# Feed forward's up projection as seven block products (Strassen), its squares through DRAM, the down projection afterwards in four blocks

## The diff under test

The up projection is written as a 2 x 2 block product: weights a11, a12, a21, a22 are quarters of 128 outputs by 512 inputs (two old tiles make one block n of 16), the operand's blocks y11, y12, y21, y22 are 512 features by 512 tokens. Seven products replace eight: their operand factors (y22, y11, y11+y22, y12-y22, y21-y11, y12+y11, y21+y22, in this order of i) are formed once, split once and kept through the stage (`FH`, `FL`); their weight factors are formed in every block: DVE adds quarters (`up_sum`, for i = 0, 1, 2, 5, 6), ACT makes high parts (`up_hi`), POOL low parts (`up_lo`). Each product has 4 x 3 matmuls. ACT copies the first three products out of PSUM (`kept`), DVE forms the four outputs from them and the other four products, with relu and rN; ACT squares them; SP stores them in DRAM (`D_f`, [32, 128, 1024]). There is one place for the raw weights of a block: `up_load` of the next waits for the last weight sum. After the up projection, the down projection runs over four blocks of 1024 hidden features, 8 tiles of K = 8 each; their operand is loaded from `D_f` (`down_load`), its high part made by ACT, its low part by DVE (first block) or POOL. `w_ada` is loaded once per tile and reduced in tiles 2 to 23 of the down projection. The diff, cut:

```diff
-    for f in range(9):
-        tiles += [(I["w_ff1"][4 * f + j], 8) for j in range(4)] if f < 8 else []
-        tiles += [(I["w_ff2"][8 * (f - 1) + m], 4) for m in range(8)] if f else []
+    tiles += [(I["w_ff2"][t], 8) for t in range(32)]
...
-            w_load(e, N_OUT + m + 3)
+            if m < 5:
+                w_load(e, N_OUT + m + 3)
+            if m == 6:
+                up_load(e, 0)
...
-                next_hi(e, br_act, "wo", "ff", "g_mlp", m, h)
+                block_hi(e, m, h)
                 sum_sq_act(e, br_act, "wo", m, h)
+                if m >= 4 and h == 1:
+                    factor_hi(e, 2, m - 4)
+                if m == 7 and h == 0:
+                    up_hi(e, 0, 0)
+                    up_hi(e, 0, 1)
...
+    UH = [quarter(WH, 0), quarter(WH, 1), quarter(WH, 2), quarter(WH, 3), quarter(WRr, 0), quarter(aqr, 2), quarter(aqr, 0)]
+    UL = [quarter(WL, 0), quarter(WL, 1), quarter(WL, 2), quarter(WL, 3), quarter(WRr, 1), quarter(aqr, 3), quarter(aqr, 1)]
+    US = [quarter(WLf, 0), quarter(WLf, 1), quarter(WLf, 2), a11, a22, quarter(aq2, 3), quarter(aq2, 1)]
+    UP_SUM = {0: (a11, a12, ALU.add), 1: (a21, a22, ALU.add), 2: (a11, a22, ALU.add), 5: (a21, a11, ALU.subtract),
+              6: (a12, a22, ALU.subtract)}
...
+    UP_OUT = ((0, 1), (1, 0), (1, 1), (0, 0))
+    def up_slot(n, b):
+        return (h_last[b], 7 + b) if n == 15 else (h_slots[(4 * n + b) % 7], (4 * n + b) % 7)
...
+    def up_load(e, n):
+        for t in range(2):
+            if n == 0:
+                e.wait_ge(*on("w_lo", (97, 99)[t]))
+            else:
+                e.wait_ge(*on("up.sum", n - 1, 6))
+                e.wait_ge(*on("up.lo", n - 1, 3 + t))
+            e.dma_start(WR[:, (1 - t) * 1024:(2 - t) * 1024], I["w_ff1"][2 * n + t]).then_inc(*d_up[t].up("up.raw", n, t))
...
+    def up_sum(e, n, i):
+        p, q, op = UP_SUM[i]
+        for t in range(2):
+            e.wait_ge(*on("up.raw", n, t))
+        up_unit_free(e, n, i)
+        e.tensor_tensor(US[i], p, q, op).then_inc(*ff_dve.up("up.sum", n, i))
+    def up_hi(e, n, i):
+        if i in UP_SUM:
+            e.wait_ge(*on("up.sum", n, i))
+        else:
+            e.wait_ge(*on("up.raw", n, i - 3))
+            up_unit_free(e, n, i)
+        e.activation(UH[i], US[i], AF.Copy).then_inc(*ff_act.up("up.hi", n, i))
+    def up_lo(e, n, i):
+        e.wait_ge(*on("up.hi", n, i))
+        e.tensor_tensor(UL[i], US[i], UH[i].bitcast(F32), ALU.subtract).then_inc(*ff_pool.up("up.lo", n, i))
...
+    def factor_sum(e, i, k):
+        to = quarter(FS[i], k)
+        if i == 2:
+            e.wait_ge(*on("ff.y", 1, k))
+            e.wait_ge(*on("ff.y", 0, k))
+            e.tensor_tensor(to, quarter(y11, k), quarter(y22, k), ALU.add).then_inc(*br_dve.up("ff.psum", i, k))
+            return
+        m, h, raw, op = {3: (k, 1, y22, ALU.subtract), 4: (k + 4, 0, y11, ALU.subtract), 5: (k, 1, y11, ALU.add),
+                         6: (k + 4, 0, y22, ALU.add)}[i]
+        e.wait_ge(*on("w_used", 99))
+        e.scalar_tensor_tensor(to, xc(m)[:, half(h)], pr("g_mlp", m), quarter(raw, k), ALU.mult, op).then_inc(
+            *ff_dve.up("ff.psum", i, k))
+    def factor_hi(e, i, k):
+        e.wait_ge(*on("ff.psum", i, k))
+        e.activation(quarter(FH[i], k), quarter(FS[i], k), AF.Copy).then_inc(*(br_act if i == 2 else ff_act).up("ff.phi", i, k))
+    def factor_lo(e, s, i, k):
+        e.wait_ge(*on("ff.phi", i, k))
+        e.tensor_tensor(quarter(FL[i], k), quarter(FS[i], k), quarter(FH[i], k).bitcast(F32), ALU.subtract).then_inc(
+            *s.up("ff.plo", i, k))
...
+    def down_load(e, j):
+        q, k = divmod(j, 8)
+        if q == 0:
...
+            else:
...
+                e.wait_ge(*on("up.free", 15, 3))
+        elif q == 1:
...
+        else:
+            e.wait_ge(*on("w_used", N_FF + 8 * q - 9))
+        for h in range(2):
+            e.wait_ge(*on("h.out", j, h))
+        e.dma_start(DS[q % 2][:, k * T:(k + 1) * T], D_f[j]).then_inc(*d_fin[k].up("h.in", j))
...
     def ff_sp(e):
+        for n in range(16):
+            if n < 15:
+                up_load(e, n + 1)
+            if n:
+                up_store(e, n - 1, 3)
+            if n < 15:
+                for b in range(3):
+                    up_store(e, n, b)
+        for t in (0, 2):
+            e.wait_ge(*on("up.sum", 15, 6))
+            for i in (3, 4):
+                e.wait_ge(*on("up.lo", 15, i))
+            w_load(e, N_FF + t)
+        for k in (2, 3, 0, 1, 4, 5):
+            down_load(e, k)
+        up_store(e, 15, 0)
+        for k in (6, 7):
+            down_load(e, k)
+        e.wait_ge(*on("up.mm", 15, 4))
+        w_load(e, N_FF + 1)
+        for b in range(1, 4):
+            up_store(e, 15, b)
+        for a in range(2):
+            ada_load(e, a)
+        for t in range(32):
+            q, m = divmod(t, 8)
+            for a in ada_of(t):
+                if a + 2 < 48:
+                    ada_load(e, a + 2)
             w_load(e, N_FF + t + 3)
+            if q < 3:
+                down_load(e, 8 * q + 8 + m)
+    def ada_load(e, m):
+        e.wait_ge(*(on("ada.ev", m - 2, 1) if m > 1 else on("ada.bc", 1, 1)))
+        e.dma_start((ac2, acq)[m % 2], I["w_ada"][m]).then_inc(*d_ada[m % 2].up("ada", m))
     def ff_pe_(e):
+        for n in range(16):
+            for i in range(7):
+                bk = up_bank(n, i)
+                e.wait_ge(*on.bank(bk, "up.kept" if i < 3 else "up.free", n, i))
+                e.wait_ge(*on("up.lo", n, i))
+                for k in range(4):
+                    if n == 0:
+                        e.wait_ge(*on("ff.plo", i, k))
+                    whi, wlo = (w[i][:, k * 128:k * 128 + 128] for w in (UH, UL))
+                    xhi, xlo = quarter(FH[i], k), quarter(FL[i], k)
+                    e.matmul(bank[bk][:, :], whi, xhi, start=k == 0, stop=False)
+                    e.matmul(bank[bk][:, :], whi, xlo, start=False, stop=False)
+                    mm = e.matmul(bank[bk][:, :], wlo, xhi, start=False, stop=k == 3)
+                mm.then_inc(*ff_pe.up("up.mm", n, i))
+                if n + i == 0:
+                    norm_pe(e, NORM_FF)
+        for t in range(32):
+            q, m = divmod(t, 8)
...
+    def up_keep(e, n, j):
+        if n == 0:
+            e.wait_ge(*(on("ff.psum", 5, 3) if j == 2 else on("wo.sum")))
+        else:
+            e.wait_ge(*on("up.free", n - 1, (6, 4, 3)[j]))
+        e.wait_ge(*on("up.mm", n, j))
+        e.activation(kept[j], bank[up_bank(n, j)][:, :], AF.Copy).then_inc(*ff_act.up("up.kept", n, j))
+    def up_square(e, n, b):
+        to, _ = up_slot(n, b)
+        e.wait_ge(*on("up.ev", n, b))
+        e.activation(to, to, AF.Square).then_inc(*ff_act.up("up.sq", n, b))
...
     def ff_act_(e):
         A = ff_act
+        for i in (2, 3, 4):
+            up_hi(e, 0, i)
+        for k in range(4):
+            factor_hi(e, 3, k)
+        up_keep(e, 0, 0)
+        for k in range(4):
+            factor_hi(e, 4, k)
+        up_keep(e, 0, 1)
         rstd_act(e, rN, 1024, T, (6, 7), ("ff",))
+        up_hi(e, 0, 5)
+        for k in range(4):
+            factor_hi(e, 5, k)
+        up_hi(e, 0, 6)
+        for k in range(4):
+            factor_hi(e, 6, k)
+        for n in range(16):
+            if n:
+                up_keep(e, n, 0)
+                up_keep(e, n, 1)
+            up_keep(e, n, 2)
+            if n < 15:
+                for i in (0, 1, 2, 3):
+                    up_hi(e, n + 1, i)
+                up_square(e, n, 0)
+                up_hi(e, n + 1, 4)
+                up_square(e, n, 1)
+                up_hi(e, n + 1, 5)
+                up_square(e, n, 2)
+                up_square(e, n, 3)
+                up_hi(e, n + 1, 6)
+        e.wait_ge(*on("up.mm", 15, 1))
+        w_split_hi(e, N_FF)
+        for k in (2, 3, 0, 1):
+            down_hi(e, k)
+        up_square(e, 15, 0)
+        for k in (4, 5):
+            down_hi(e, k)
+        up_square(e, 15, 1)
+        for k in (6, 7):
+            down_hi(e, k)
+        up_square(e, 15, 2)
+        up_square(e, 15, 3)
+        e.wait_ge(*on("up.mm", 15, 3))
+        w_split_hi(e, N_FF + 1)
+        for t in range(32):
+            q, m = divmod(t, 8)
+            w_split_hi(e, N_FF + t + 2)
+            if q < 3:
+                down_hi(e, 8 * q + 8 + m)
+            else:
+                for h in range(2):
+                    if t == 24 and h == 0:
+                        e.wait_ge(*on("w_used", N_FF + 23))
                     next_hi(e, A, "ff", "ple", "g_ple", m, h)
                     sum_sq_act(e, A, "ff", m, h)
+    def up_first_dve(e):
+        V = ff_dve
+        up_sum(e, 0, 2)
+        for k in range(4):
+            factor_sum(e, 3, k)
+            if k:
+                factor_lo(e, V, 3, k - 1)
+        factor_sum(e, 4, 0)
+        factor_lo(e, V, 3, 3)
+        for k in range(1, 4):
+            factor_sum(e, 4, k)
+        up_sum(e, 0, 5)
```

(139 more changed lines are left out.)

182 lines of the change are left out of this document (90 added, 92 removed).

## The computation

```python
        x = x + merged @ w_out[l]
        h2 = rmsnorm(x, g_mlp[l])
        x = x + jnp.square(jax.nn.relu(h2 @ w_ff1[l])) @ w_ff2[l]
        ple_gate = jax.nn.sigmoid(rmsnorm(x, g_ple[l]) @ w_ple_gate[l])
```

## The kernel as it stood

| what | value |
|---|---|
| median of the runs | 3725.55 us |
| the profiled execution's own span | 3725.8 us |
| PE busy | 3503.7 us (94%), 18441 matmuls |
| DVE, ACT, POOL busy | 2167.7, 1530.9, 728.3 us |
| mean granted clock of PE | 0.976 |

### Profiler output for the unedited kernel

The page is one execution under the profiler, slowest core; times in us unless marked ns, Lnnn a source line. Parts: engine busy times, 40 slices in busy tenths (PEclk is TensorE's granted clock), DMA queues, the critical chain, the costliest instruction groups (busy, mean ns, idle before and its releaser), DMA issues. The chain is left out here.

```text
span 3725.8 us, 45897 instructions
## 1 busy us (share of the span) xinstructions
PE 3503.7 (94%) x18441; PEld 2900.5 (78%) x18441; DVE 2167.7 (58%) x2864; ACT 1530.9 (41%) x1905; POOL 728.3 (20%) x330
## 2 busy tenths in 40 slices
PE   6999999999899999999999889999888799999996
PEld 4566777677687778888887667777676799999996
DVE  3334446636357545545425453636655899999996
ACT  3244442234212322222224242343444677777674
POOL 3111111112123212222222111111222111122210
PEclk9999999999999999999999999999899899999998
DMA  3111113143454234444311124131632999999996
GB/s 129 41 46 63 51 63 120 57 144 119 172 182 154 79 119 143 149 147 142 133 43 58 42 85 142 64 114 64 206 115 88 373 382 379 379 380 376 382 381 239
DMA packets 126691, 609.57 MB, mean 164 GB/s; under 512 B 14289, under 2 KB 15705, under 8 KB 101650
## 3 DMA queue, kind: packets, MB, share of 16 engines
q1 hardware_dynamic: 121730, 589.34, 43.2%
q0 software_dynamic: 4608, 16.78, 1.7%
q10 hardware_dynamic: 144, 0.52, 0.0%
HBM read 524.34 MB, written 82.22 MB: 163 GB/s over the span
## 5 line engine op out<-in xcount | busy, mean ns | idle before, releaser
L264 PE MATMUL bank<-XH,WH 128*128 128x512 f32 (+1 forms) x2568 | 1031.5, 402 | 51.2 <-ACT stg L1883 8.6
L266 PE MATMUL bank<-XH,WL 128*128 128x512 f32 (+1 forms) x2568 | 1002.1, 390 | 0.0
L265 PE MATMUL bank<-XL,WH 128*128 128x512 f32 (+1 forms) x2568 | 999.0, 389 | 0.0
L252 POOL TENSOR_TENSOR WL<-WR,WH 128x1024 fp32r<-128x1024 f32 (+1 forms) x249 | 497.8, 1999 | 2178.1 <-ACT WH L244 2178.1
L264 PEld LDWEIGHTS bank<-XH,WH 128*128 128x128 f32 x2568 | 487.4, 190 | 190.4 <-issue 45.9
L265 PEld LDWEIGHTS bank<-XL,WH 128*128 128x128 f32 x2568 | 488.0, 190 | 104.5 <-issue 6.4
L266 PEld LDWEIGHTS bank<-XH,WL 128*128 128x128 f32 x2568 | 487.5, 190 | 104.2
L244 ACT ACTIVATE WH<-WR 128x1024 fp32r<-128x1024 f32 (+1 forms) x249 | 216.3, 869 | 592.2 <-PE bank L266 578.1
L3096 DVE TENSOR_TENSOR EL<-ER,EH 128x2816 fp32r<-128x2816 f32 x120 | 369.1, 3082 | 3.8 <-POOL warm L3339 3.8
L3091 ACT ACTIVATE EH<-ER 128x2816 fp32r<-128x2816 f32 x120 | 306.4, 2562 | 152.4 <-PE bank L3157 90.7
L3155 PE MATMUL bank<-EH,WH 128*128 128x352 f32 x1024 | 336.0, 328 | 1.5 <-DVE WL L3257 1.5
(11 more groups left out here) (524 smaller groups left out, 5045.8 us busy)
## 6 DMA issues: line engine op xcount, KB each, us to landing
ER<-in_wu_dram SPq DMA_DIRECT2D x48, 1408.0 KB, 9.4
ER<-in_wd_dram SPq DMA_DIRECT2D x40, 1408.0 KB, 9.7
aq<-in_w_ada_dram SPq DMA_DIRECT2D x96, 512.0 KB, 3.7
WR<-in_w_in_dram SPq DMA_DIRECT2D x89, 512.0 KB, 4.4
ER<-in_wg_dram SPq DMA_DIRECT2D x32, 1408.0 KB
res<-in_wg_dram SPq DMA_DIRECT2D x16, 1408.0 KB, 8.7
res<-in_wu_dram SPq DMA_DIRECT2D x16, 1408.0 KB, 8.3
WR<-in_wg_dram SPq DMA_DIRECT2D x16, 1408.0 KB, 8.8
```

The lines of the kernel that those rows point to most:

```text
L252: e.tensor_tensor(WL[:, n % 2 * 1024:n % 2 * 1024 + m], raw, hi.bitcast(F32), ALU.subtract).then_inc(*w_lo.up("w_lo", n))
L264: e.matmul(bank[bk][:, 0:b - a], whi, xhi, start=k == 0, stop=False)
L265: e.matmul(bank[bk][:, 0:b - a], whi, xlo, start=False, stop=False)
L266: mm = e.matmul(bank[bk][:, 0:b - a], wlo, xhi, start=False, stop=k == K - 1)
```

## On the chip

The kernel now needs 0.75% more time.

The changed kernel takes 3747.89 us (median of 5 runs, 3744.67 to 3752.26), the kernel before 3722.66 us in the same rounds. The ratio is 1.0075, 95% interval 1.0061 to 1.0088: slower by 25.2 us, clear of the 0.5% band. The profiled execution's span is 3743.7 us against 3725.8. The forecast was 3742 (range 3703 to 3765), with 44% on "within 0.5%", the likeliest outcome, and 41% on "slower", which is what came.

A forecast was written before the change was run, and what follows sets the result against it. PE bounds the kernel before; after the change a serial load-DVE ring of 21.3 us would. Start to 1326, 14 rounds, drain, 31 down tiles and broadcast end at 2021.8, +16.0 on 3725.8: 3742 us, range 3703 to 3765.

The forecast's parts named there:

- Removed work: Up projection: 1344 matmuls instead of 1536, taking 43.9 us from PE; one block is then 19.2 us.
- The round: Up blocks: load 5.4, DVE 11.4 and POOL collisions 4.4 run serially, 21.3 us a block against PE's 19.2.
- DVE's inserts: Up blocks, walked through by product: POOL's subtractions delay DVE operations with two SBUF inputs, 4.4 us a round.
- Rival A: Up phase: the round is hidden and PE sets the pace; 3707 us, with a quicker start 3700; chance 20%.
- the earlier trace rows's alternation: Evidence against A: with work queued on both, DVE and POOL alternate strictly, 1.72 us a pair, costing DVE 1.1.
- B: Up blocks: POOL holds the port for the full 1.30 us, decided from a 21.5 us round on; 3764 us, chance 19%.
- PE's wait: Up phase: PE would stand 2.1 us in front of each block, waiting on POOL's subtraction.
- the loss was hidden: Up phase: a clock fall after PE's stand loses 1.5 us, below the 2.1 us stand, so adds nothing.
- The start: Block 0: port collisions and queue order make PE end it at 1336, 45 us after the start instead of 19.2.
- The change to the down projection: After block 15: first half tile done at 1670.5, 13 us later than PE alone (bounds 8 and 18); second at 1678.
- Costed at nothing: each of the 32 down tiles: Down projection: POOL, ACT, DVE and DMA work fits within 10.97 us a tile, so PE hides it.
- the sum said 16.0: Whole feed forward: its end moves from 2005.85 to 2021.8, +16.0 us on the profiled 3725.8, giving 3742.

The follow-up runs named there:

- sums_first: Against the changed kernel, a block's last two weight sums go ahead of its last two outputs, ACT and SP reordered to match: 3714.8 us, ratio to before 0.9984.
- turn_order: Against the changed kernel, down projection's loads of squares go ahead of `w_ada` and one tile earlier, ACT and POOL following: 3737.21 us, ratio to before 1.0051.

## Afterwards

### Why the prediction came out as it did

- **Removed work, right.** 192 matmuls; with PE never idle (sums_first) a round is 19.2.
- **The round, right.** 21.2 us from 21.3. Load 5.3 of 5.4. DVE's inserts are 0.13, 1.1, 1.1, 0.68 and 1.05, together 4.1 of 4.4, at the operations named. Rival A (PE sets the pace) fell with the earlier trace rows's alternation; B (1.30 a collision, round from 21.5 on) with the 1.1, and its six collisions a round are five, in the walk as in the trace. PE's wait was 1.60 to 2.09 in front of a block (0.8 at the first), of 2.1. The granted clock was 0.99 in the up phase; the one time that it fell, behind 1568.18, the loss was hidden, as argued.
- **The start, near, by two errors that cancel.** Product 0's last quarter at 1294.30 (1294.1), the norm at 1295.51 (1295.4), product 4 at 1313.53 after 7.6 (1313.9 after 8). DVE's last sum ended at 1324.06, 2 us before the 1326; DVE's stand ahead of factor 5 was 2.3, not 3.4. The first round was 23.3 (1328.91 to 1352.19), as POOL's leftover of block 0 fell into it. By block 15 the two cancel, which is luck: the last matmul of the up phase ended at 1651.07, forecast 1651.8.
- **The change to the down projection, right.** Waits 5.5, 0.7, 0.2 and 3.4; its second half tile ended at 1676.5 (1678).
- **"Costed at nothing: each of the 32 down tiles" is the step that failed.** I added up POOL, ACT, DVE and the bytes in a tile of 10.97 us and found each below it. The sum was right: where no block changes, PE is at 100%. But three times the operand itself changes, and then the load of the last squares must come through SP's queue, behind loads of `w_ada` that wait for DVE. That was a chain, the kind of thing that I had walked through for the up phase and not here. It cost waits of 5.6, 1.3 and 1.2 us and the clock after the first. The part behind the up phase was forecast at 370.0 us (1651.8 to 2021.8) and took 381.4; in turn_order it takes 370.6. In the whole feed forward +16.0 was forecast and +26.5 came.
- **The time, near by two differences.** 3742 was summed on a profile of before that was 5 us long behind the feed forward. The profile after, at 3743.7, looks like a hit; by the medians the change costs 25.2 and the sum said 16.0. Since 0.5% is 18.6, the missed 10 us moved the outcome from the band, which I held likeliest, to "slower".

### What to carry to other kernels

Where one buffer is refilled between the last use and the first use of the same in-order engine, add up the whole ring (load, every instruction of the engine, collisions), not each engine's share: here 5.3 + 15.9 beat PE's 19.2 with DVE at 72%, and two weight sums moved ahead of two outputs, with ACT and SP in the same order, took 25 us off the up phase. Then look for every place where an operand is replaced while the pipeline runs, and follow its load through the queue that issues it: what stands ahead there, and what does that wait for. A gain at the head of a ring shows only when the ring no longer sets the pace, so try such edits together.
